# Quads of modulation columns at a unit's end in the dense stage, and no columns for a third layer

**Profile.** How to read it: one execution, slowest core, us unless ns; L and a number is a source line. 1 busy time by engine, 2 the same in 40 slices (tenths; PEclk the granted TensorE clock), 3 DMA queues, 4 the chain that set the end, 5 groups by cost and what they waited for, 6 DMA issues and landing times.

```text
span 1704.8 us, 27109 instructions
## 1 busy us (share of the span) xinstructions
PE 1658.0 (97%) x10021; PEld 1333.3 (78%) x10021; DVE 1014.5 (60%) x1736; ACT 871.0 (51%) x1471; POOL 657.1 (39%) x414
## 2 busy tenths in 40 slices
PE   6999999999999999999989999999999999999997
PEld 5788887777888877777768888777778887777775
DVE  2226567564451189999860384775635314899997
ACT  2443345544533357778634334454544234587884
POOL 0545464334476621001125554534346675111002
PEclk8999999999999999999999999999999999999999
DMA  8833344343556459999865334344354653999994
GB/s 310 284 103 107 107 148 124 106 180 136 206 202 210 173 210 403 373 369 369 310 224 187 99 115 142 107 131 141 131 192 149 244 198 115 365 385 366 372 364 156
DMA packets 120811, 367.13 MB, mean 215 GB/s; under 512 B 11964, under 2 KB 34044, under 8 KB 120704
## 3 DMA queue, kind: packets, MB, share of 16 engines
q1 hardware_dynamic: 95024, 323.99, 52.5%
q0 software_dynamic: 6624, 24.18, 3.8%
q10 hardware_dynamic: 19056, 17.52, 3.3%
HBM read 341.71 MB, written 23.93 MB: 214 GB/s over the span
## 4 chain that ended last, share of the span: by engine, by line
PE 71%; DVE 14%; issue 5%; ACT 4%; DMA 3%; POOL 1%; SPq 1%; ACTq 0%; DVEq 0%; POOLq 0%
PE G L1335 18%; PE G L1337 17%; PE G L1336 17%; DVE wlo L1858 6%; ACT whi L973 3%; DVE pA L1858 2%; PE T L1649 2%; PE O L1392 2%; DMA x_scratch<-pA 2%; PE S L1635 1%; PE O L1680 1%; PE S L1335 1%; DVE prob L1858 1%; PE S L1337 1%; PE S L1336 1%
## 5 line engine op out<-in xcount | busy, mean ns | idle before, releaser
L812 POOL TENSOR_TENSOR wlo<-raw,whi 128x1024 fp32r<-128x1024 f32 x198 | 488.8, 2474 | 561.2 <-ACT whi L965 561.2
L1335 PE MATMUL G<-whi,hhi 128*128 128x512 f32 (+1 forms) x1440 | 579.1, 402 | 11.2 <-DVE wlo L1858 5.4
L1337 PE MATMUL G<-whi,hlo 128*128 128x512 f32 (+1 forms) x1440 | 558.7, 388 | 0.0
L1336 PE MATMUL G<-wlo,hhi 128*128 128x512 f32 (+1 forms) x1440 | 558.4, 388 | 0.0
L1335 PEld LDWEIGHTS G<-whi,hhi 128*128 128x128 f32 x1440 | 271.4, 188 | 89.0 <-DVE wlo L1858 20.8
L1337 PEld LDWEIGHTS G<-whi,hlo 128*128 128x128 f32 x1440 | 271.3, 188 | 57.6
L1336 PEld LDWEIGHTS G<-wlo,hhi 128*128 128x128 f32 x1440 | 271.9, 189 | 47.3
L965 ACT ACTIVATE whi<-raw 128x1024 fp32r<-128x1024 f32 x204 | 214.7, 1054 | 103.2 <-PE G L1337 73.3
L1858 DVE TENSOR_TENSOR wlo<-raw,whi 128x1024 fp32r<-128x1024 f32 x150 | 179.7, 1219 | 6.7 <-ACT whi L973 3.7
L973 ACT ACTIVATE whi<-raw 128x1024 fp32r<-128x1024 f32 x144 | 152.7, 1061 | 33.1 <-PE G L1337 18.5
L973 ACT ACTIVATE whi<-pA 128x1024 fp32r<-128x1024 f32 x72 | 76.4, 1061 | 41.5 <-PE G L1337 22.9
(11 more groups left out here) (385 smaller groups left out, 2349.9 us busy)
## 6 DMA issues: line engine op xcount, KB each, us to landing
raw<-in_units SPq DMA_DIRECT2D x426, 512.0 KB, 5.0
pA<-in_units SPq DMA_DIRECT2D x78, 512.0 KB, 6.0
pB<-in_units SPq DMA_DIRECT2D x72, 512.0 KB, 6.3
h_sorted<-sig POOLq DMA_DIRECT2D x12, 514.0 KB, 7.2
hs<-h_sorted POOLq DMA_DIRECT2D x10, 514.0 KB, 7.5
y_sorted<-yo POOLq DMA_DIRECT2D x10, 512.0 KB, 7.2
bias<-in_nat_bias ACTq DMA_DIRECT2D x16, 256.0 KB, 3.6
kT<-in_units SPq DMA_DIRECT2D x6, 512.0 KB, 4.7
```

The costliest lines, as they stand in the source:

```text
L812: lo_done.of(nc.gpsimd.tensor_tensor(wlo[:, k, :], raw[:, POS_OF[g] % RAW, :], whi[:, k, :].bitcast(F32), ALU.subtract))
L1335: nc.tensor.matmul(dst, st_hi, mv_hi, start=start, stop=False)
L1336: nc.tensor.matmul(dst, st_hi, mv_lo, start=False, stop=False)
L1337: return nc.tensor.matmul(dst, st_lo, mv_hi, start=False, stop=stop)
```

**Old kernel.**

| what | value |
|---|---|
| median of 3 runs | 1705.46 us (1700.32 to 1705.67) |
| the profiled execution | 1706.39 us, span 1704.8 us |
| mean granted TensorE clock | 0.993 |
| busy share of the span: PE, DVE, ACT, POOL | 97%, 60%, 51%, 39% |
| PE's longest waits, by releaser | experts' `elo` from DVE 6.4 us, `wlo` from DVE 5.4 us, a first DMA 5.0 us |
| matmuls that make quads between units (L1392) | 35.2 us busy in all, none of it after a wait |
| spacing of two big matmuls in a unit | about 0.23 us |

**Reference program.**

```python
def trunk_layer(x, cond, lp_norm, lp_mix, lp_moe, ctx, lam_init):
    norm_mix_l, norm_ffn_l, w_mod_l, b_mod_l = lp_norm
    mod = jax.nn.silu(cond) @ w_mod_l + b_mod_l            # (6 * D,), from 48 column blocks of 128
    sh1, sc1, g1, sh2, sc2, g2 = jnp.split(mod[..., None, :], 6, axis=-1)
    h = rmsnorm(x, norm_mix_l) * (1.0 + sc1) + sh1
    y, new = mixer_sublayer(h, lp_mix, ctx, lam_init)      # w_in, four mixers A-D, gates, w_branch, w_out
    x = x + g1 * y
    h = rmsnorm(x, norm_ffn_l) * (1.0 + sc2) + sh2
    x = x + g2 * hier_moe(h, *lp_moe)                      # 16 gated experts, top 2 of one group of 4
    return x, new

def reference(...):
    ...
    for l in range(DEPTH):                                 # DEPTH = 2
        ...
        yp, ctx_new = trunk_layer(yp, c_ctx, lp_norm, lp_mix, lp_moe, None, lam_init)
        ...
        ys, _ = trunk_layer(ys, c, lp_norm, lp_mix, lp_moe, ctx_l, lam_init)
    y_prompt = rmsnorm(yp, norm_final)
    y_sample = rmsnorm(ys, norm_final)
```

**Patch.** It does two things. In the dense stage the quad goes from its place after token tile 0 to the end of the same unit, ahead of the attention step (`sn`, `pv`, `pt`, `sc`) that stands there; `modv` stands right behind the second quad of a pair. If no attention step is there, it is appended at the end. In the last layer the eight weight blocks for a next layer are not loaded, the two quads, their ScalarE copy, the two transposes and the VectorE steps are left out, and three waits on them go.

```diff
     for j in range(16, NMOD):
         q = 36 + j // MQ * MQ + MQ - 1
         q += q in (63, 75)
-        put_inside(q, 1, ("mod", j))
+        quad = [("mod", j)] + ([("modv", j // KD)] if j % KD == KD - 1 else [])
+        at = next((i for i, p in enumerate(after[q]) if p[0] in ("pv", "pt", "sc", "sn")), len(after[q]))
+        after[q][at:at] = quad
         if j % KD == KD - 1:
-            put_inside(q, 1, ("modv", j // KD))
             put(37 + j, ("modt", j // KD))
...
                         need(sc_pe, len(AU) - 1)
-                        for j in range(3):
+                        more_layers = l < DEPTH - 1
+                        for j in range(3 if more_layers else 0):
                             next_layer(j)
                         need(*unit_done(LAST_UNIT[CHUNK_NO["branch", (3, 1)]]))
-                        for j in range(3, 5):
+                        for j in range(3, 5 if more_layers else 3):
                             next_layer(j)
...
-                        for j in range(5, NEXT):
+                        for j in range(5, NEXT if more_layers else 5):
                             released(last_of(j - 3))
                             next_layer(j)
...
                         for r in range(RAW):
-                            if r == 2:
+                            if r not in (2, 3, 4) or not more_layers:
+                                released(last_of(r))
+                            elif r == 2:
                                 need(nx_pe, NEXT - 1)
-                            elif r not in (3, 4):
-                                released(last_of(r))
                             expert_load(RAW + r, RAW)
...
-                        pool.wait_ge(*nx_pe.at(l, NEXT - 1))
+                        if l < DEPTH - 1:
+                            pool.wait_ge(*nx_pe.at(l, NEXT - 1))
...
-                        act.wait_ge(*nx_pe.at(l, NEXT - 1))
-                        nx_act.of(nc.scalar.activation(mrow, G[:, 0, 0:2 * P], ACT.Copy))
+                        if l < DEPTH - 1:
+                            act.wait_ge(*nx_pe.at(l, NEXT - 1))
+                            nx_act.of(nc.scalar.activation(mrow, G[:, 0, 0:2 * P], ACT.Copy))
...
                             need(*evacuated(CHUNK_NO["wout", 1], 0))
-                            quad(0)
-                            quad(1)
+                            if l < DEPTH - 1:
+                                quad(0)
+                                quad(1)
                             need(*evacuated(CHUNK_NO["wout", 1], 1))
                             keep_busy(G[:, 1, 0:P], BUSY_NORM)
...
                             rt_pe.of(mm)
-                            turned()
+                            if l < DEPTH - 1:
+                                turned()
                             keep_busy(G[:, 1, 0:P], BUSY_RANK)
...
                 def next_mods():
-                    need(nxt_pe, 0)
-                    nx_dve.of(next_cols())
+                    if l < DEPTH - 1:
+                        need(nxt_pe, 0)
+                        nx_dve.of(next_cols())
```

**Outcome.** Change in run time: +0.28%.

The changed kernel took 1708.41 us (median of 20 runs, 1705.41 to 1712.78), the kernel before 1704.95 us in the 20 runs beside it. The ratio is 1.0028, with an interval of 1.0021 to 1.0035: 0.0028 x 1704.95 = 4.8 us slower, and the interval stands for 3.6 to 6.0 us. (The two medians alone lie 3.5 us apart.) The profiled execution took 1710.49 us.

What follows compares the result with a forecast made beforehand. The prediction took TensorE to set the pace, so only its own time or new waits counted. Its terms, -2 + 2 + 2 - 0.5, came to about 1.5 us more: 1706 us, between 1698 and 1713, within 0.3% at 0.60.

Steps and rivals of the forecast that it cites:

- Fewer switches between big and narrow matmuls: Dense stage, five quads a layer ahead of attention: saved switches gain 0.2 us each, 2 us less in all.
- 0.3 us for switching: TensorE around a quad inside its unit: about 0.3 us of 2.55 us, left after normal spacings and the quad's starts.
- The copy of bank O lies open: Value step after a pair's second quad: ScalarE's copy uncovered, about 0.5 us at two quads a layer, 2 us more.
- Late ring places: Next unit's weights: ring places free some 4 us later, delaying softmax and branch D's scores, 1 us a layer, 2 us more.
- Leaving out the last layer's quads saves nothing in its norm: Last layer's second norm: dropped quads stood in a wait for normalised rows until 1441.12 us, so no time saved there.
- small steps of the routing: Last layer's routing: leaving out small steps saves perhaps 0.5 us.
- The strongest way to the other side: All 16 quads: each saved switch worth 0.5 us, open waits vanish in slack, 1697 us; faster by over 0.3% given 0.18.

**Why the time was forecast right and the sum was not.**

The change made the kernel 4.8 us slower (ratio 1.0028, 1.0021 to 1.0035; 1708.41 against 1704.95 us), from two causes. With the quads moved alone it took 1707.25 against 1703.90 us (ratio 1.0017, about 2.9 us): after the second quad of a pair (a quad is 64 narrow matmuls into PSUM bank `O`) TensorE now stands waiting 0.58 to 0.8 us for ScalarE to copy bank `O`, three times in each layer. With the last layer's quads left out alone it took 1706.58 us (ratio 1.0011, about 1.9 us; the interval just reaches 1, the trace shows the loss): TensorE then idles 4.2 us ahead of the norm's transposes and its clock falls to 1.2 GHz. In the profile of the whole change the first cause costs 1.1 us in each dense stage and the second 2.9 us. The prediction, 1706 us and within 0.3%, held, but its sum of 1.5 us was a third of the change. Part of that is luck: 2 us forecast for a late softmax never came and stood in for losses that were not foreseen, and 0.28% is only just within 0.3%.

- **Fewer switches between big and narrow matmuls, forecast as 0.2 us at five quads of a layer.** The mechanism is there: the first quads of a pair gained 0.24, 0.20 and 0.04 us, and with these alone moved the kernel took 1702.90 us, a ratio of 0.9991 (0.9983 to 1.0000). The size was off: at unit 71 next to nothing came, so three gains make 0.5 us a layer. The working behind it also took 1.77 us for the starts of a quad's 64 matmuls; in the trace they span 1.7 us (371.2 to 372.9 us), so its 0.3 us for switching should have been 0.4 us. At the two second quads with an attention step behind them (59, 67) any gain was eaten by the wait.
- **The copy of bank O lies open, forecast as 0.5 us at two quads of a layer.** Right in kind, too small in size. I counted only the attention's value step as one that waits for the copy, and missed that behind the second quad at unit 76 the transposes of the copied columns follow at once: 0.58 us there, and 0.67 to 0.8 us at each of the others, 4.0 us of wait in both layers where I had 2 us. This is the main term of the dense stage: with the second quads back inside their units and the first left at the end, the dense stages were 0.4 and 0.5 us shorter in the profile, from a step ahead of the first moved quad to the end, where with all moved they were 1.1 us longer each.
- **Late ring places (weight buffers that come free later) would delay ScalarE's softmax, forecast as 1 us a layer.** It didn't come. The quad at unit 59 came 2.7 us later in its layer, where I had said some 4; weights landed in 5.1 us, and no unit behind a moved first quad got longer; ScalarE and the ring had more slack than I gave them.
- **Leaving out the last layer's quads saves nothing in its norm.** The first half was right: the transposes wait for normalised rows, and these came no sooner. Nor did the 0.5 us forecast for small steps of the routing come: with the gap filled, norm and routing took as long as before, to 0.02 us. But I stopped at "saves nothing". The dropped quads had kept TensorE at work for 3.6 us of that wait; without them the busy-work behind them (identity matmuls that nobody reads) ran at once and 4.2 us stayed empty. In the profile the clock is granted at 1.00 until 1440 us and at 0.50 from there past the first transposes; six of these took 1.54 us instead of 0.87 us, the norm and routing lost 1.5 us, and a second fall in the experts (0.63 us a matmul instead of 0.39 to 0.40) lost another 1.4 us. With 13 identity matmuls in the quads' place, and everything else of the change kept, the gap was 1.28 us and the clock stayed at 1.00 in both places. That filling keeps the clock up is shown by this trace; that it saves time is not: the kernel took 1706.64 us, a ratio of 1.0022 (1.0011 to 1.0033), which by its time alone can't be told from the whole change.
- **The strongest way to the other side, 1697 us by 0.5 us at all 16 quads,** had no ground: no quad gained more than 0.24 us.

On the clock, the Trainium skill's page "TensorE: Matmul & The Clock Gate", under "HAM oscillation — how this bites in real kernels", says that a wait between bursts of matmuls can bring the throttle back, so that the next burst starts cold. The trace agrees: the burst behind the 4.2 us wait started at half clock.

One thing stays open. In the profile of the whole change layer 1 lost a further 1.0 us ahead of its first moved quad, at a wait of 1.3 us for ScalarE's copy of a transposed query (`qT`). The other kernels with the same quads moved don't show it, so I don't put it down to the change, but nothing here shows its cause.

**What to carry to other kernels.**

Before moving work on the engine that sets the pace, look at who reads its result and what the engine does next: a copy that was free under 3 us of matmuls costs its full 0.4 us and two hand-overs (0.15 and 0.14 us at unit 59) once the next step needs the same bank. Move the pieces with no reader close behind (here the first quads alone: 1702.90 against 1703.90 us, ratio 0.9991, 0.9983 to 1.0000) and leave the others. And matmuls that nobody reads may still be keeping the clock up: when they are taken out of a wait, put cheap work there, or price what follows at half clock.

**What I had not expected of the hardware.**

The clock fell within a wait of 4.18 us, 2.1 us or so after the last matmul had ended (1437.98 us; the stretch from 1440 us shows 0.52), and was back by about 1447 us. A later wait of only 1.78 us, in the experts, went with a second fall, in both profiles that had the first one. There the first matmuls behind the wait still ran at full speed: the clock is 1.00 from 1480.60 to 1481.00 us and 0.50 from there to 1484.40 us, while TensorE was at work. The length of that wait does not tell the cases apart. In the kernel before it was 1.68 us, with the gap filled 1.77 us, and in both the matmuls after it kept their 0.39 us:

```profile
1478.09 0.49 PE L1335 MATMUL S<-whi,ehi 128*128 128x512 f32 x1 [1.68 <-DVE elo L1858]
1478.41 0.39 PE L1336 MATMUL S<-wlo,ehi 128*128 128x512 f32 x1
1477.43 0.49 PE L1340 MATMUL S<-whi,ehi 128*128 128x512 f32 x1 [1.77 <-DVE elo L1867]
1477.76 0.39 PE L1341 MATMUL S<-wlo,ehi 128*128 128x512 f32 x1
```

The first two rows are of the kernel before, the others of the one with the gap filled. In the six profiles the second fall came only behind a first one, and not by the wait's length; what brings it, these runs don't show.
